# Half of the late adaLN blocks of the second stage summed by VectorE, bias rows by DMA, and half of the query and gate splits on GpSimd

## The chip, the cores and the metric

The kernel runs on one Trainium2 chip, on all 8 of its cores. Each core computes its share of the tokens (80 of them: 16 sample tokens and 64 prompt tokens) and, for attention, the keys and values of all 528 tokens it sees. Nothing is exchanged between cores. The metric is the device time in microseconds of the slowest of the 8 cores.

## What is computed

One transformer block with two attention branches and a layer of retrieved experts, in float32 (D = 2048):

```python
h = jax.nn.silu(c) @ w_ada + b_ada                 # adaLN: 6 * 2048 columns
sh1, sc1, g1, sh2, sc2, g2 = split(h, 6)
xm = _rmsnorm(x, norm_mix) * (1 + sc1) + sh1
fq, fk, fv, ff, bq, bk, bv, ga, gb = parts of xm @ w_in
ya, yb = fox attention (forget gates), band attention (relative bias)
merged = sigmoid(ga) * (ya @ w_branch_fox) + sigmoid(gb) * (yb @ w_branch_band)
x = x + g1 * (merged @ w_out)
xf = _rmsnorm(x, norm_ffn) * (1 + sc2) + sh2
x = x + g2 * _peer(xf, ...)                        # top-k of product keys, 128 experts per token
```

The condition c has two rows on a core: one for the prompt tokens, one for the sample tokens. The adaLN product is therefore 2 rows by 12,288 columns, with 2048 terms in each sum.

## The kernel before

The adaLN columns are cut into 24 blocks of 512. Blocks 0 to 7 (shift and scale of the first norm) are needed at once and fill the first stage. Blocks 8 to 23 are the "late" ones: 8 to 21 are computed in the second stage, in between other work, and written to a DRAM scratch array `ada_tokens`; 22 and 23 come in the third stage. The second stage also computes the keys and values (`kv`), the queries and the gates (`wide`), and both attentions. The third stage has the branch, output and query products and the top-k search, and after it the experts are gathered by GpSimd's indirect DMAs.

**One stream of weight tiles.** All weights pass through `WeightStream` (line 90) as tiles of 128 x 1024 floats (512 KB), in the order of a list, `plan`, into a ring of RAW = 8 buffers `weight_raw`. SyncE issues the loads (`load`, line 149): tile n waits until tile n - 8 has been used. A tile is of one of these kinds. A "whole" tile goes to TensorE as it is (adaLN weights, cached keys and values). A "split" tile is cut in two: ScalarE rounds it to fp32r (`round`, L172, into `weight_hi`), and VectorE ("dve") or GpSimd ("pool") subtracts (`subtract`, L183, into `weight_lo`); TensorE then multiplies three times. There are SPLIT = 3 pairs of hi and lo buffers. Every kv tile and every part tile is split by "pool", every wide tile by "dve". `earlier_splits` (line 445) moves split tiles ahead of up to AHEAD = 3 whole ones in the plan.

**One order for all engines.** `mix_schedule` (line 362) writes a list of steps, and TensorE, VectorE, ScalarE and GpSimd each walk the same list in order and do their part of every step. `split_limits` (line 459) says how far ahead of a step ScalarE and GpSimd (three split tiles in the second stage) and VectorE (two) may split; VectorE subtracts at the beginning of a step, ahead of that step's own work. In the second stage come four steps with the last parts of the first keys and values, then eight steps with the forget gates and the first attention, then 24 rounds (p from 2 to 7, m from 0 to 3, called here k = 0 to 23) and a tail of nine steps. A round before the change is:

- `kv` (p, m): 2 tiles, 96 matmuls (L324), which end in one of two PSUM slots; VectorE empties it (L990 to L992)
- `some_ada`: the store of a finished block, then the turn of a newly finished block, then 4 adaLN tiles in rounds 0 to 11, none in round 12 and 3 in rounds 13 to 23
- `some_wide`: 3 wide tiles in rounds 0 to 11, 2 from round 12 on
- one step of attention (`scores`, `turn_v`, `turn` or `values`); rounds 12 to 15 have a step of the sample tokens' attention too, which reads 8 cached tiles in round 12

What is left (7 adaLN tiles, 12 wide ones) is done in the tail.

**An adaLN block before.** It has 8 tiles, each with two chunks of 128 rows of weights. `multiply_tile` (line 229) multiplies with the 32 padded columns of the condition as the stationary operand (L238), chunk by chunk into the four 32-row strips of one PSUM bank, so that four such matmuls lie beside each other. At tile 2 of a late block one more matmul (L233) adds its bias row. `copy` (L250) takes the bank to SBUF, `turn` (L261) multiplies by `add_tokens`, which sums the four strips and gives each of the 80 tokens its row, `keep` (L280) copies that into the single buffer `ada_staged`, once the store before it has landed, and `store` (L287, on ScalarE's queue) writes it to DRAM.

A wide block also has 8 tiles, in one PSUM bank: after its last tile VectorE copies the bank out (L974 for queries, L979 for gates), and TensorE waits for this copy before the first tile of the next wide block.

## Time and profile before

| what | us |
|---|---|
| median of 3 runs (1579.22 to 1595.87) | 1579.28 |
| the profiled execution, device time | 1586.06 |
| span of its slowest core (6), first to last instruction | 1584.3 |
| spans of the 8 cores | 1553.6 to 1584.3 |

Spans and busy times are microseconds, means of one instruction are nanoseconds. PE is TensorE's matmuls and PEld its weight loads, DVE is VectorE, ACT ScalarE, POOL GpSimd, SP SyncE; a "q" behind the name is the engine's queue or sequencer. The slices give busy shares in tenths, PEclk the clock granted to TensorE as a share of full speed. "[4.81 <-PE psum L324]" behind an instruction means that its engine was idle for 4.81 us ahead of it, until line 324 of TensorE released it. A float32 matmul can show as two records.

### The profile page before, as it was taken

To read this page: it belongs to the slowest core of one execution; us is meant where nothing else is said; L and a number is where in the kernel's file an instruction comes from. 1 tells how busy PE (TensorE), PEld (TensorE's weight loads), DVE (VectorE), ACT (ScalarE), POOL (GpSimd) and SP (SyncE) were. 2 spreads that over 40 slices of the span, in tenths; PEclk is the share of its full clock that TensorE was granted. 3 is DMA by queue.
4 is the path that set the end of the run, shared out by engine and by line. 5 is a ranking of instruction groups with operands and counts; after the bars stand their busy time and mean duration, and the time that the engine had idled before them with its cause. 6 is when DMAs were issued, how large, how long until landed. Compare 5 with 4: busy or idle time off the path is not lost. (4 is left out here: it accounts for less than half of the span.)

```text
span 1584.3 us, 16931 instructions; the slowest of 8 cores (1553.6 to 1584.3 us)
## 1 busy us (share of the span) xinstructions
PE 1410.5 (89%) x7088; PEld 843.1 (53%) x7088; DVE 575.3 (36%) x939; ACT 267.5 (17%) x366; POOL 323.2 (20%) x240
## 2 busy tenths in 40 slices
PE   6899998999999989999979978986667667999997
PEld 4377762687777767688844323734444442222221
DVE  3244544222333322132343113696777773000002
ACT  2122333222222212122222001111111110000000
POOL 0233110122222212132201000003323322223320
PEclk9799987788999989999989999999999999999998
DMA  9999688567677775776579997889999999999995
GB/s 289 326 287 288 194 252 254 168 213 241 215 238 242 240 252 194 237 238 208 204 243 309 328 300 271 275 265 333 343 330 345 337 338 341 332 343 338 340 334 200
DMA packets 103004, 436.64 MB, mean 276 GB/s; under 512 B 15896, under 2 KB 16160, under 8 KB 81440
## 3 DMA queue, kind: packets, MB, share of 16 engines
q1 hardware_dynamic: 71136, 259.36, 50.3%
q0 software_dynamic: 23040, 167.78, 30.9%
q10 hardware_dynamic: 8752, 8.42, 1.8%
q8 instruction: 56, 0.92, 0.2%
q14 instruction: 20, 0.16, 0.0%
HBM read 429.94 MB, written 5.57 MB: 275 GB/s over the span
## 5 line engine op out<-in xcount | busy, mean ns | idle before, releaser
L183 POOL TENSOR_TENSOR weight_lo<-weight_raw,weight_hi 128x1024 fp32r<-128x1024 f32 x64 | 155.3, 2436 | 534.5 <-ACT weight_hi L172 534.4
L172 ACT ACTIVATE weight_hi<-weight_raw 128x1024 fp32r<-128x1024 f32 x160 | 169.3, 1059 | 544.0 <-PE psum L324 233.9
L1244 PE MATMUL psum<-expert_rows,group_weights 128*32 128x512 f32 x640 | 245.4, 598 | 5.7 <-DVE group_weights L1457 5.4
L1446 DVE CUSTOM_DVE_ANT_0 expert_rows<-expert_rows,psum 128x2048 f32<-128x2048 f32 x80 | 183.1, 2288 | 67.2 <-DMA expert_rows<-in_expert_u,expert_index 65.9
L1234 PE MATMUL psum<-token_hi,pick_token 128*128 128x512 f32 x320 | 135.0, 422 | 77.5 <-DVE hidden L1446 76.7
L183 DVE TENSOR_TENSOR weight_lo<-weight_raw,weight_hi 128x1024 fp32r<-128x1024 f32 x96 | 122.1, 1276 | 141.5 <-ACT weight_hi L172 141.5
L324 PE MATMUL psum<-xm_hi,weight_hi 128*128 128x264 f32 x768 | 163.0, 295 | 2.4 <-DVE value_or_pad L1041 1.2
L1244 PEld LDWEIGHTS psum<-expert_rows,group_weights 128*32 128x32 f32 x640 | 63.5, 110 | 187.2 <-issue 150.1
L324 PE MATMUL psum<-xm_lo,weight_hi 128*128 128x264 f32 x768 | 160.6, 292 | 0.0
L324 PE MATMUL psum<-xm_hi,weight_lo 128*128 128x264 f32 x768 | 160.4, 291 | 0.0
L238 PE MATMUL psum<-weight_raw,const_cond 128*32 128x512 f32 x768 | 139.1, 662 | 13.9 <-DMA weight_raw<-in_w_ada 13.9
L1498 POOL DMA_INDIRECT expert_rows<-in_expert_u,expert_index x80 | 75.1, 939 | 370.6 <-DVE expert_index L1432 206.8
L324 PEld LDWEIGHTS psum<-xm_hi,weight_hi 128*128 128x128 f32 x768 | 124.3, 197 | 7.5 <-issue 5.3
L1235 PE MATMUL psum<-token_lo,pick_token 128*128 128x512 f32 x320 | 126.5, 395 | 0.0
L1234 PEld LDWEIGHTS psum<-token_hi,pick_token 128*128 128x128 f32 x320 | 60.7, 190 | 122.7 <-DVE hidden L1446 109.5
L324 PEld LDWEIGHTS psum<-xm_lo,weight_hi 128*128 128x128 f32 x768 | 123.8, 196 | 0.0
L324 PEld LDWEIGHTS psum<-xm_hi,weight_lo 128*128 128x128 f32 x768 | 123.6, 197 | 0.0
L1498 POOL DMA_INDIRECT expert_rows<-in_expert_v,expert_index x80 | 74.9, 937 | 174.6 <-PE psum L1244 157.7
L1462 DVE COPY weight_raw<-psum 128x512 f32<-128x512 f32 x4 | 2.5, 685 | 245.9 <-PE psum L1244 245.9
L295 PE MATMUL psum<-weight_hi,xm_hi 128*80 128x512 f32 x192 | 81.4, 424 | 11.0 <-DVE weight_lo L183 7.1
L296 PE MATMUL psum<-weight_lo,xm_hi 128*80 128x512 f32 x192 | 78.5, 409 | 0.0
L297 PE MATMUL psum<-weight_hi,xm_lo 128*80 128x512 f32 x192 | 78.3, 408 | 0.0
(237 smaller groups left out, 1380.2 us busy)
## 6 DMA issues: line engine op xcount, KB each, us to landing
weight_raw<-in_w_ada SPq DMA_DIRECT2D x192, 512.0 KB, 7.8
weight_raw<-in_w_wide SPq DMA_DIRECT2D x96, 512.0 KB, 7.7
weight_raw<-in_w_kv SPq DMA_DIRECT2D x48, 512.0 KB, 6.3
weight_raw<-in_w_branch SPq DMA_DIRECT2D x32, 512.0 KB, 9.0
weight_raw<-in_w_out SPq DMA_DIRECT2D x32, 512.0 KB, 7.8
weight_raw<-in_w_peer_query SPq DMA_DIRECT2D x32, 512.0 KB, 5.0
weight_raw<-in_w_kv_first SPq DMA_DIRECT2D x16, 512.0 KB, 9.1
x_features<-in_x_features SPq DMA_DIRECT2D x4, 1056.0 KB, 12.5
```

Of the source, the lines that this page charges most:

```text
L172: act.activation(self.hi[j % SPLIT][:], self.raw[:, n % RAW], ACT.Copy).then_inc(self.rounded, 1)
L183: eng.tensor_tensor(self.lo[j % SPLIT][:], self.raw[:, n % RAW], self.hi[j % SPLIT][:].bitcast(F32), ALU.subtract).then_inc(self.divided[w ...
L238: mm = pe.matmul(bank[q * QUAD:(q + 1) * QUAD, :], self.cond_act[:, chunk, :], w[:, kk * WIDE:(kk + 1) * WIDE], start=(chunk < 4), stop=(c ...
L295: pe.matmul(out, x_hi(chunk), w_hi[:, at], start=(chunk == 0), stop=False, skip_group_check=True)
L296: pe.matmul(out, x_hi(chunk), w_lo[:, at], start=False, stop=False, skip_group_check=True)
L297: mm = pe.matmul(out, x_lo(chunk), w_hi[:, at], start=False, stop=(chunk == tiles * KPT - 1), skip_group_check=True)
L324: mm = pe.matmul(out[h][:, 0:HALF], w[:, at], x[:, chunk, h * HALF:(h + 1) * HALF], start=(chunk == 0 and j == 0), stop=(chunk == DC - 1 a ...
L1234: pe.matmul(out, one, x_hi[:, at], start=True, stop=False)
L1235: mm = pe.matmul(out, one, x_lo[:, at], start=False, stop=True)
L1244: mm = pe.matmul(c.bank(n)[g * QUAD:(g + 1) * QUAD, :], wide_w[:, t, :], rows[:, i % RING, n * WIDE:(n + 1) * WIDE], start=(t < GROUPS), s ...
L1446: dve.tensor_tensor_reduce(out=rows[:, t % RING, :], in0=rows[:, t % RING, :], in1=c.bank(4 * (t % 2), 4), scale=1.0, scalar=0.0, op0=ALU. ...
L1498: pool.indirect_dma_start(out=rows[:, i % RING, :], out_offset=None, in_=table, in_offset=bass.IndirectOffsetOnAxis(ap=idx_t[:, t:t + 1], ...
```

## The change

- Of the late blocks, those with odd numbers from 9 to 21 (`SUMMED`, seven blocks, 56 tiles) don't go to TensorE as tiles. VectorE multiplies each chunk by a column of the condition, once for the prompt row and once for the sample row, and adds it to a running sum of 128 x 512: four instructions per tile (`add_tile`), the first of each sum a tensor_scalar, all others scalar_tensor_tensor. Each waits for the one two before it.
- A summed block is turned by two matmuls instead of one: over all 128 partitions with ones in the columns of the prompt tokens, and the same for the sample tokens.
- The bias matmuls are gone. The bias row is loaded, spread over 80 partitions, into the staging buffer by ScalarE's DMA queue (`load_bias`, at the seventh tile of a block), and `keep` adds the product to it. There are two staging buffers, one for even and one for odd blocks. Blocks 22 and 23 get their bias rows by one load on SyncE's queue in the third stage.
- The wide tiles go by turns to "pool" (even tiles) and "dve" (odd tiles).
- The order is new: in a round come the stores and turns, then the first summed tiles, 2 adaLN tiles (1 from round 13 on), the wide tiles, then the other summed tiles. There are 1 and 2 summed tiles at these places in rounds 0 and 1, 1 and 1 in rounds 2 to 22, none in 23. Five adaLN tiles are left for the tail.
- Some buffers move: the forget gates' values, `ungroup`, and the block row buffers.

```diff
+SUMMED = tuple(range(ADA_FIRST + 1, ADA_LATE, 2))
+TURN_NO = {n: i for i, n in enumerate(n for n in range(ADA_BLOCKS) if n not in SUMMED)}
+SPLITTERS = ("pool", "dve")
...
@@ load
+                elif kind == "summed":
+                    sp.wait_ge(self.added, 2 * KPT * (self.count[before] + 1))
...
+    def add_tile(self, dve, n, i, turned):
+
+        j = self.summed_tiles
+        at = self.ws.summed_at[j]
+        w = self.ws.raw[:, at % RAW]
+        self.summed_tiles += 1
+        if i == 0:
+            dve.wait_ge(self.c.out_read, turned)
+        dve.wait_ge(self.ws.loaded[at % RAW], 16 * (at // RAW + 1))
+        for kk in range(KPT):
+            chunk, half = i * KPT + kk, slice(kk * WIDE, (kk + 1) * WIDE)
+            for which, sums in enumerate(self.sums):
+                done = 2 * KPT * j + 2 * kk + which
+                by = self.cond_act[:, chunk, which:which + 1]
+                if chunk == 0:
+                    dve.tensor_scalar(sums, w[:, half], by, None, ALU.mult).then_inc(self.ws.added, 1)
+                else:
+                    dve.wait_ge(self.ws.added, done - 1)
+                    dve.scalar_tensor_tensor(out=sums, in0=w[:, half], scalar=by, in1=sums, op0=ALU.mult,
+                                              op1=ALU.add).then_inc(self.ws.added, 1)
...
@@ multiply_tile
-        if i == 2 and n >= ADA_FIRST:
-            m = n - ADA_FIRST
-            pick = self.k["ident"][0:ADA_BLOCKS - ADA_FIRST, m:m + 1].broadcast_to([ADA_BLOCKS - ADA_FIRST, QUAD])
-            pe.matmul(bank[0:QUAD, :], pick, self.k["b_late"][:], start=False, stop=False, skip_group_check=True)
...
@@ turn
+        if n in SUMMED:
+            pe.wait_ge(self.ws.added, 2 * DC * (SUMMED.index(n) + 1))
+            for which, sums in enumerate(self.sums):
+                mm = pe.matmul(a[0:OWN, :], self.k["tokens_of"][which], sums, start=(which == 0), stop=(which == 1))
+            mm.then_inc(c.out_ready, 1)
+            c.count_fill()
+            return
...
@@ keep
-            if m:
-                dve.wait_ge(self.stored, 16 * m)
-            op = dve.tensor_copy(self.staged[:], a[0:OWN, :])
+            rows = self.late[:, m * WIDE:(m + 1) * WIDE] if n >= ADA_LATE else self.staged[m % 2][:]
+            if n < ADA_LATE:
+                dve.wait_ge(self.bias_in[m % 2], 16 * (m // 2 + 1))
+            else:
+                dve.wait_ge(self.late_bias_in, 16)
+            op = dve.tensor_tensor(rows, a[0:OWN, :], rows, ALU.add)
         op.then_inc(c.out_read, 1)
+
+    def load_bias(self, act, n, bias):
+
+        m = n - ADA_FIRST
+        if m >= 2:
+            act.wait_ge(self.stored[m % 2], 16 * (m // 2))
+        act.dma_start(self.staged[m % 2][:], bias[:, m * WIDE:(m + 1) * WIDE].broadcast_to([OWN, WIDE])).then_inc(self.bias_in[m % 2], 16)
...
@@ mix_schedule
+        close()
+        some("ada", ada, 2)
         some_wide(4)
-        some_ada(3)
+        some("sum", summed, 1)
...
     for p in range(2, 2 * PAIRS):
         for m in range(4):
+            step_no = 4 * (p - 2) + m
             steps.append(("kv", p, m))
-
+            close()
+            adding = 3 if step_no < 2 else 0 if step_no == 4 * (2 * PAIRS - 2) - 1 else 2
+            some("sum", summed, adding // 2)
             if p <= PAIRS:
-                some_ada(4)
+                some("ada", ada, 2)
             elif (p, m) > (PAIRS + 1, 0):
-                some_ada(3)
-            else:
-                some_ada(0)
+                some("ada", ada, 1)
             some_wide(3 if p <= PAIRS else 2)
+            some("sum", summed, adding - adding // 2)
...
-    some_ada(len(ada))
-    some_ada(0)
...
@@ mix_stage
+        ada.sums = [rstd[:, 0:WIDE], ada.rows[1][:]]
...
+                    if name == "sum":
+                        if step[1:] == (SUMMED[0], 0):
+                            dve.wait_ge(normed_ready, DC)
+                        before = [n for n in SUMMED if n < step[1]]
+                        ada.add_tile(dve, step[1], step[2], emptied["ada_turn", before[-1] if before else ADA_FIRST - 1])
...
@@ final_stage
+                sp.dma_start(ada_rows[:, early * WIDE:], inp["b_late"][:, early * WIDE:].broadcast_to(
+                    [OWN, (ADA_BLOCKS - ADA_LATE) * WIDE])).then_inc(ada.late_bias_in, 16)
...
@@ build
-            plan += [(kind, inp[array][at + i]) for i in range(n)]
+            plan += [(SPLITTERS[at % 2] if step[0] == "wide" else kind, inp[array][at + i]) for i in range(n)]
```

## Rows read from the trace of the kernel before

**Rows 1.** Spans and mean granted clock of cores 4 and 6.

```profile
core 4: 1564.3 us, clock 0.967
core 6: 1584.3 us, clock 0.947
```

**Rows 2.** The page, core 6: busy slices of TensorE, its clock, GB/s of DMA.

```profile
PE   6899998999999989999979978986667667999997
PEclk9799987788999989999989999999999999999998
GB/s 289 326 287 288 194 252 254 168 213 241 215 238 242 240 252 194 237 238 208 204 243 309 328 300 271 275 265 333 343 330 345 337 338 341 332 343 338 340 334 200
```

**Rows 3.** Windows, core 4: parts of stage two; PE busy, PEclk, DMA share, GB/s.

```profile
206.00:298.00 92.00, 83.31 (x436) 0.89 0.77 251
298.00:547.00 249.00, 244.90 (x1698) 1.00 0.65 241
547.00:778.00 231.00, 220.66 (x1558) 0.96 0.63 214
778.00:834.00 56.00, 44.51 (x270) 0.94 0.84 281
```

**Rows 4.** Groups by line and shape, core 4, rounds 0 to 11 (298 to 547 us).

```profile
L238 PE MATMUL psum<-weight_raw,const_cond 128*32 128x512 f32 x192 | 24.3, 602 | 0.0
L233 PE MATMUL psum<-const_b_late,const_ident 16*32 16x512 f32 x12 | 6.2, 599 | 0.0
L261 PE MATMUL psum<-ada_rows,const_add_tokens 128*80 128x512 f32 x12 | 6.2, 598 | 0.7 <-DVE kv_pair L992 0.7
L295 PE MATMUL psum<-weight_hi,xm_hi 128*80 128x512 f32 x72 | 29.3, 407 | 2.6 <-DVE gate_staged L979 1.8 <-DVE q_rows L974 0.8
L183 POOL TENSOR_TENSOR weight_lo<-weight_raw,weight_hi 128x1024 fp32r<-128x1024 f32 x24 | 56.9, 2392 | 195.3 <-ACT weight_hi L172 195.3
L183 DVE TENSOR_TENSOR weight_lo<-weight_raw,weight_hi 128x1024 fp32r<-128x1024 f32 x36 | 47.3, 1313 | 55.1 <-ACT weight_hi L172 55.0
```

**Rows 5.** Timeline, core 4, round 2: start, length, engine, instruction.

```profile
340.94 0.17 DVE L990 COPY kv_new<-psum 128x16 f32<-128x16 f32 x1 [3.50 <-PE psum L324]
341.00 1.06 ACT L172 ACTIVATE weight_hi<-weight_raw 128x1024 fp32r<-128x1024 f32 x1 [4.81 <-PE psum L324]
341.80 0.69 DVE L280 COPY ada_staged<-psum 80x512 f32<-80x512 f32 x1
342.40 1.21 DVE L183 TENSOR_TENSOR weight_lo<-weight_raw,weight_hi 128x1024 fp32r<-128x1024 f32 x1
344.65 0.46 PE L295 MATMUL psum<-weight_hi,xm_hi 128*80 128x512 f32 x1
346.36 1.06 ACT L172 ACTIVATE weight_hi<-weight_raw 128x1024 fp32r<-128x1024 f32 x1 [4.30 <-PE psum L297]
```

**Rows 6.** Groups, VectorE, core 4, third stage and experts.

```profile
L1356 DVE SCALAR_TENSOR_TENSOR x_norm<-x_norm,norm_cols,ada_rows 80x512 f32<-80x512 f32 x4 | 2.7, 746 | 0.0
L1479 DVE SCALAR_TENSOR_TENSOR x_norm<-x_own,final_cols,weight_raw 80x1024 f32<-80x1024 f32 x2 | 2.5, 1278 | 0.0
L1341 DVE SCALAR_TENSOR_TENSOR expert_rows<-ada_rows,expert_rows 80x2048 f32<-80x2048 f32 x1 | 2.3, 2278 | 0.0
```

**Rows 7.** Timeline, core 4: GpSimd and VectorE with two SBUF operands each.

```profile
347.50 4.74 POOL L183 TENSOR_TENSOR weight_lo<-weight_raw,weight_hi 128x1024 fp32r<-128x1024 f32 x2 [16.36 <-ACT weight_hi L172]
351.24 2.08 DVE L183 TENSOR_TENSOR weight_lo<-weight_raw,weight_hi 128x1024 fp32r<-128x1024 f32 x1
548.51 5.50 POOL L183 TENSOR_TENSOR weight_lo<-weight_raw,weight_hi 128x1024 fp32r<-128x1024 f32 x2 [10.81 <-ACT weight_hi L172]
548.78 0.68 DVE L1007 TENSOR_TENSOR cum_or_v_bias<-cum_or_v_bias,const_mask 128x512 f32<-128x512 f32 x1
```

**Rows 8.** Timeline, core 4, rounds 0, 12 and 23 end their kv; then the tail.

```profile
298.51 0.17 DVE L990 COPY kv_new<-psum 128x16 f32<-128x16 f32 x1 [3.50 <-PE psum L324]
...
547.31 0.17 DVE L990 COPY kv_new<-psum 128x16 f32<-128x16 f32 x1 [3.49 <-PE psum L324]
...
778.05 0.18 DVE L990 COPY kv_new<-psum 128x16 f32<-128x16 f32 x1 [3.49 <-PE psum L324]
...
798.59 0.69 DVE L280 COPY ada_staged<-psum 80x512 f32<-80x512 f32 x1 [6.85 <-DMA ada_tokens<-ada_staged]
...
803.36 0.71 PE L295 MATMUL psum<-weight_hi,xm_hi 128*80 128x512 f32 x1 [5.64 <-DVE weight_lo L183]
```

More of the change, by code:

```diff
@@ L207, in load_consts @@
         at += width
+    k["tokens_of"] = [k["first"][:, b:b + OWN] for b in (0, P)]
     return k
@@ new lines, in __init__, with bank, buffer @@
+        self.bias_in = [c.sem(f"ada_bias_in{b}") for b in range(2)]
+        self.late_bias_in = c.sem("ada_late_bias_in")
+    def bank(self, n):
+        return self.c.bank(4 + TURN_NO[n] % 2)
+    def buffer(self, n):
+        return self.rows[0 if ADA_FIRST <= n < ADA_LATE else n % 2]
+    def add_tile(self, dve, n, i, turned):
[17 more added lines that the diff above has]
+                                              op1=ALU.add).then_inc(self.ws.added, 1)
@@ L247, in copy @@
         dve.wait_ge(self.ws.whole_used, self.last_tile[n] + 1)
-        if n >= 2:
-            dve.wait_ge(*self.c.full_at[self.turned_slot[n - 2]])
-        dve.tensor_copy(self.rows[n % 2][:], self.c.bank(4 + n % 2)).then_inc(self.rows_ready, 1)
+        back = 1 if ADA_FIRST < n <= ADA_LATE else 2
+        if n >= back:
+            dve.wait_ge(*self.c.full_at[self.turned_slot[TURN_NO[n] - back]])
+        dve.tensor_copy(self.buffer(n)[:], self.bank(n)).then_inc(self.rows_ready, 1)
     def turn(self, pe, n):
@@ L382, in some_ada, with some @@
         turns.clear()
-        for n, i in ada[:count]:
-            steps.append(("ada", n, i))
+    def some(name, tiles, count):
+        for n, i in tiles[:count]:
+            steps.append((name, n, i))
             if i == WIDE_TILES - 1:
                 turns.append(n)
-        del ada[:count]
+        del tiles[:count]
     def some_wide(count):
@@ L406, in mix_schedule @@
         if step[0] in ("forget", "forget_turn", "scores", "turn_v"):
-            some_ada(3)
+            close()
+            some("ada", ada, 2)
+            some("sum", summed, 1)
             some_wide(2)
@@ L432, in mix_schedule @@
         steps.append(step)
-        some_ada(0)
+        close()
+        some("ada", ada, 2)
         some_wide(2)
-    some_ada(0)
+    close()
+    close()
     return steps
 def tiles_of_step(step):
-    return {"kv": 2, "ada": 1, "wide": 1, "part": 1}.get(
+    return {"kv": 2, "ada": 1, "sum": 1, "wide": 1, "part": 1}.get(
         step[0], (8, 4)[step[1]] if step[0] in ("s_scores", "s_values") else 0)
@@ L449, in earlier_splits @@
         at = len(moved)
-        if tile[0] != "whole":
-            while at and len(moved) - at < AHEAD and moved[at - 1][0] == "whole" and passed[at - 1] < SPLIT - 1:
+        if tile[0] in SPLITTERS:
+            while at and len(moved) - at < AHEAD and moved[at - 1][0] not in SPLITTERS and passed[at - 1] < SPLIT - 1:
                 at -= 1
@@ L1512, in build @@
         source = {"kv": ("w_kv", "pool"),
-                  "part": ("w_kv_first", "pool"), "ada": ("w_ada", "whole"), "wide": ("w_wide", "dve")}
+                  "part": ("w_kv_first", "pool"), "ada": ("w_ada", "whole"), "sum": ("w_ada", "summed"), "wide": ("w_wide", "dve")}
         for step in mix_schedule():
```

84 lines of the change are left out of this document (49 added, 35 removed).

## The prediction

> **What bounds the kernel now.** I first read the spans of the cores [rows 1]: 1564.3 us on core 4, 1584.3 on core 6, which ran at a lower mean clock. Then the slices of the page [rows 2]: of 40 slices of 39.6 us, the second stage (206 to 834 us on core 4, up to 851 on core 6) fills about numbers 6 to 22. There TensorE is at 9 tenths almost everywhere while the DMA moves 168 to 254 GB/s in most of them, against 330 to 345 in the experts' part. So the second stage is bound by TensorE and the stages after it by DMA. In core 6 the granted clock stays at 0.8 or less from slice 6 to 9; as this is not the case on core 4, I price with core 4 and carry the difference over.
>
> The windows of core 4 [rows 3] cut the stage in four: the first twelve steps (92 us, DMA 0.77), rounds 0 to 11 (249 us, TensorE 98% busy, DMA 0.65), rounds 12 to 23 (231 us, 96%), the tail (56 us, 79% busy, DMA 0.84). In rounds 0 to 11 TensorE waits for next to nothing: 2.6 us ahead of the wide tiles [rows 4]. Work taken off TensorE is there worth its full time, as long as nothing else becomes late.
>
> **What the change takes off TensorE.** 192 records are 48 adaLN tiles in 24.3 us: 0.51 us each, cheap since four matmuls lie beside each other. 12 records are 6 bias matmuls in 6.2 us: 1.03 each. 12 records are 6 turns: 1.03 each [rows 4]. A summed block's turn has two such matmuls, 2.06. Over the stage: 56 tiles x 0.51 = 28.4, 14 bias matmuls x 1.03 = 14.4, less 7 x 1.03 = 7.2 for the doubled turns, makes 35.6 us. By part:
>
> - first twelve steps: 8 tiles, 3 bias, 1 turn moved out: -8.2
> - rounds 0 to 11: 24 tiles (12.2), 6 bias (6.2); turns fall in rounds 0, 4, 8 (ordinary) and 0, 3, 7, 11 (summed), 11.4 instead of 6.2: -13.2
> - rounds 12 to 23: 22 tiles, 4 bias, turns 8.2 instead of 4.1: -11.1
> - tail: 2 tiles, 1 bias, 1 turn: -3.1
>
> **What it puts on VectorE and GpSimd.** scalar_tensor_tensor of 512 columns on 80 partitions: 2.7 us for four, 0.68 each [rows 6]. The new ones have 128 partitions and write over their second operand; the 2048-column row that does this takes 2278 ns, the same rate. Four per tile: 2.7 us, 56 tiles: 151 us. Off VectorE go 48 splits of 1.31 [rows 4]: 63 us. GpSimd gets them at 2.39: +115. In a round of 20.7 us (298.51 to 547.31 is 12 rounds [rows 8]) VectorE then has some 11 us of work and GpSimd 8.4: neither is full.
>
> Here a rule speaks against the change. The Trainium skill (Vector Engine (DVE) Microarchitecture Reference, Points that are easy to get wrong) states that a scalar_tensor_tensor with two SBUF sources that are not bf16 runs at half the throughput. By that rule the sums would cost VectorE twice the 151 us. The float32 rows of two SBUF operands show 1278 ns for 1024 columns and 2278 for 2048 [rows 6], about the rate of the tensor_tensor of 1024 columns (1.21 [rows 5]), so the trace does not bear it out.
>
> **The two engines exclude each other.** GpSimd's two splits from 347.50 take to 352.24. VectorE's split began at 351.24 and took 2.08 instead of 1.21: it ended 1.08 after GpSimd, as if it had run only then. The other way, a tensor_tensor of 0.68 on VectorE that began at 548.78 lies inside a pair of splits that takes 5.50 instead of 4.74 [rows 7]. So operations with two SBUF operands on these engines run one after the other. That makes 8.4 + 5.4 (two summed tiles) + 1.8 = 15.6 us of a round that can't overlap.
>
> **Where that makes TensorE wait.** Count from the end of a round's kv (340.86 in [rows 5]). VectorE's copies end at 0.95. ScalarE can round the third wide tile w2 only now, when the second kv tile leaves its buffer: ready at 1.2. Before, VectorE subtracted at 1.5 to 2.8 and TensorE, after a turn, four tiles, a bias and two wide tiles (3.8 + 2.8), wanted w2 at 6.6, in rounds without a turn at 4.8. Cover: 2 us. After the change TensorE wants it at 1.0 + 2.8 = 3.8 (5.8 after a summed turn). VectorE takes a summed tile before it gets to the wide steps: 0.95 to 3.65.
>
> - Odd rounds: w2 is VectorE's, 3.65 to 4.9: wait 1.1. Rounds 1 and 9: 2.2. Rounds 3, 7, 11, where the sum starts only after the turn is kept (2.8): 1 each, 3. Round 5: a wide block ends at w0, its copy comes at 5.6, and the next block's first tile was due at 2.4: 3.3. Together 8.5.
> - Even rounds: w2 is GpSimd's, wanted at 1.2. If VectorE keeps the port through its four operations, GpSimd ends at 6.1: wait 2.3 in rounds 2, 6, 10, 7 in all. If they alternate, w2 is ready at 4.0, but the summed tile is interrupted by three splits of 2.4 and ends at 10.9; in rounds 2 and 10 the wide block ends at w1, its copy comes at 11.6, and w2 waits 7.8; with 1.6 in round 6, 17. Rounds 0, 4, 8 have a turn first: nothing.
>
> The bounds are 15.5 and 25.5. Of these, 2.6 was there before [rows 4]. I take the middle: +18. Rounds 0 to 11: -13.2 + 18 = +5.
>
> From round 12 on there are two wide tiles, both split during kv, so VectorE may come late. A GpSimd split for the next kv ends at 4.05 and is wanted at 3.6 at the earliest: 0.1 us per round, 1. Round 12, which before had no adaLN tile and reads 8 cached tiles, gets two summed ones: 1.05 MB at 330 GB/s [rows 2], 3 us if nothing hides it, and it is a place where DMA is late. -11 + 4 = -7.
>
> First twelve steps: TensorE is 91% busy and DMA at 0.77 [rows 3]. I take half of 8.2: -4 (bounds 0 and -8). Tail: VectorE waits 6.85 us for the store of the single staging buffer, and TensorE 5.64 for VectorE's split behind it [rows 8]. With two buffers this goes. Next late is the split: six of the 12 wide tiles now cost 1.2 more on GpSimd in a chain with three buffers; I take 3.6 for three of them. -3.1 - 5.6 + 3.6 = -5 (bounds 0 and -9).
>
> Costed at nothing: bias loads (14 x 160 KB = 2.2 MB, on ScalarE's queue, at a DMA share of 0.65; each lies a round or more ahead of its keep; in the DMA-bound third stage the load for blocks 22 and 23 is 320 KB, 1 us at 330 GB/s, which I add), the keep with an addition (PSUM operand, 0.69 as before), and the third stage's two bias matmuls. SyncE's queue now waits for a summed tile eight tiles back; when that ends at 10.9 instead of 3.7, the five loads behind it come in one burst, still ahead of the next round.
>
> Sum: -4 + 5 - 7 - 5 + 1 = -10; core 6 at its lower clock saves slightly more: -11. From the profiled 1586.06 that gives 1575, a factor 0.993. The median shown is 1579.28: 1568.
>
> **Rivals.**
>
> 1. The waits stay small. VectorE's and GpSimd's work falls apart in time so that TensorE loses some 8 us, not 22. For it: round lengths vary by 2 us and each wait shifts the others out of the way. Against it: VectorE's order is fixed, and the summed tile stands ahead of the wide steps. -4 - 24 + 8 - 8 + 1 = -27: 1552.
> 2. Slower: the port. VectorE and GpSimd alternate, each summed tile takes up to 9.9 us, and the third wide tile, the copy between wide blocks or the next kv's first tile comes late in every one of rounds 0 to 11 by 3 us, and by 1 in rounds 12 to 23. 36 + 12 - 24 + 3 - 3 - 9 = +15: 1594. It decides from 1.5 us of new waiting per round on, over all 24. For it: 15.6 us of each round are exclusive [rows 7]. Against it: VectorE catches up during kv, which needs it for nothing but two splits.
> 3. The half rate. Were the sums to run at 1.36 us an instruction, a summed tile would take 2.7 us more, which goes into w2's wait in all of rounds 0 to 11: +32 on my forecast, 1600. That is the case in which the rule of the Trainium skill named above holds; three rows speak against it.
> 4. The DMA hides it. Rounds 0 to 11 move nine tiles (4.7 MB) in 20.7 us; shorter rounds want more than 241 GB/s from a ring that is released later. TensorE then waits for tiles. Rates of 340 elsewhere speak against. No gain but the tail's: 1576.
>
> **How the numbers follow.** Forecast 0.45, rivals 0.25, 0.20, 0.04, 0.06. A measurement of this kernel can tell about 1% from no change: faster means under 1563.5, slower over 1595. The forecast's own range is 1556 to 1580; the steps with the widest bounds are rounds 0 to 11 (10 us), first steps (8) and tail (9). Of its 0.45, 0.13 lie under 1563.5. Faster: 0.13 + 0.25 = 0.38. Same: 0.32 + 0.06 + 0.02 of the port's = 0.40. Slower: 0.18 + 0.04 = 0.22. I set the line for the port's 0.20 with its upper part, since the clock may fall behind each wait. The range 1545 to 1596 leaves out the best of rival 1, and the worst of rivals 2 and 3.
>
> **What would show it.** Right: the adaLN matmuls of the stage fall by half, no bias matmul is left; the scalar_tensor_tensor group shows 210 instructions whose shortest is near 0.68 and whose mean is clearly higher, since GpSimd is in between; GpSimd's mean split rises over 2.39; TensorE waits for L183's and the copies' successors in rounds 0 to 11 by 15 to 25 us; rounds 12 to 23 are shorter by some 7 us; no wait for `ada_staged`'s store is left. Wrong: rounds 0 to 11 shorter than before (rival 1), waits over 36 us there (rival 2), a shortest sum of 1.1 us or more (rival 3), or TensorE waiting for `in_w_ada` and `in_w_wide` (rival 4).

## The result, and the profile after

The changed kernel takes 1624.55 us (median of 5 runs, 1606.58 to 1688.12) against 1579.22 beside it (1573.87 to 1595.87); the ratio of the undisturbed runs is 1.0227, 95% interval 1.017 to 1.0283. It is slower by 2.3%, which would make 1615 us out of 1579; the prediction said 1568 us and left off at 1596. Some executions have all cores of one die at a lower clock: ratios leave these out, and of e1 to e4, in which cores 0 to 3 ran at a mean of 0.90 to 0.93, only cores 4 to 7 are read and no ratio is given.

Spans of all cores after the change (the profiled slowest core is 0):

```profile
core 0: 1622.7 us, clock 0.930
...
core 4: 1610.9 us, clock 0.950
...
core 6: 1613.0 us, clock 0.950
```

Core 4 went from 1564.3 [rows 1] to 1610.9: 46.6 us. Its windows, cut where VectorE's first copy of a round's kv (now L1062) begins, as in the table below them; the columns are, after the stretch and its length, busy us (and records) of PE, PEld, DVE, ACT and POOL, then PEclk, DMA share and GB/s:

```profile
206.00:298.00 92.00, 69.19 (x375) 44.20 (x373) 56.35 (x75) 26.23 (x27) 35.33 (x12) 0.91 0.83 249
298.00:575.00 277.00, 246.82 (x1587) 194.31 (x1588) 168.41 (x197) 65.64 (x66) 125.29 (x42) 0.93 0.73 217
575.00:720.00 145.00, 115.22 (x757) 88.77 (x755) 71.22 (x91) 24.13 (x27) 41.78 (x15) 0.86 0.56 183
720.00:822.00 102.00, 101.73 (x723) 87.26 (x720) 88.45 (x88) 25.82 (x26) 48.31 (x18) 1.00 0.68 233
822.00:878.00 56.00, 48.86 (x267) 24.61 (x266) 21.63 (x34) 15.48 (x17) 19.94 (x9) 0.97 0.94 305
```

The lengths between those copies on core 4, before and after, and what the prediction had. The stage ends with its last copy to `mixer_out`, the third stage with the first gather of the experts:

| part | before | after | difference | predicted |
|---|---|---|---|---|
| to the end of round 0's kv | 298.5 | 297.7 | -0.8 | -4 |
| rounds 0 to 11 | 248.8 | 278.2 | +29.4 | +5 |
| rounds 12 to 16 (with the sample tokens' attention) | 122.4 | 143.8 | +21.4 | -7 for 12 to 23 |
| rounds 17 to 22 | 108.3 | 102.4 | -5.9 | (in the -7) |
| round 23's kv to the end of the stage | 53.9 | 50.0 | -3.9 | -5 |
| third stage | 213.9 | 217.0 | +3.1 | +1 |
| experts | 518.5 | 521.8 | +3.3 | 0 |

All eight cores agree on the two large ones: after the change rounds 0 to 11 take 276.7 to 279.2 us on each (before: 248.8 on six cores, 257 on cores 6 and 7, whose clock was lower for a part of them), rounds 12 to 16 136.5 to 143.8 (before: 116.5 to 123.9). So there are two losses, about 29 and 21 us, and the second lies where a gain was forecast.

Of rounds 0 to 11 the windows tell more. Before, TensorE was busy for 244.9 of 249 us at clock 1.00 [rows 3]; now for 246.8 of 277 at 0.93. Its idle time rose by 26.1 us (4.1 to 30.2). Its busy time should have fallen by the 13.2 taken off, to 231.7; it is 15.1 above that. So the 28.0 us that the window grew are -13.2 + 26.1 + 15.1: less work, more waits, and 15.1 us more for the work that is left, at a lower clock. These are the groups by line that answer to [rows 4]; core 4, 298 to 575 us:

```profile
L347 PE MATMUL psum<-weight_hi,xm_hi 128*80 128x512 f32 x72 | 32.4, 451 | 28.1 <-DVE gate_staged L1051 9.4 <-POOL weight_lo L192 8.7 <-DVE q_rows L1046 6.6
L274 PE MATMUL psum<-weight_raw,const_cond 128*32 128x512 f32 x96 | 13.4, 605 | 0.0
L192 POOL TENSOR_TENSOR weight_lo<-weight_raw,weight_hi 128x1024 fp32r<-128x1024 f32 x42 | 125.3, 3002 | 163.8 <-ACT weight_hi L181 163.8
L262 DVE SCALAR_TENSOR_TENSOR x_rstd<-weight_raw,const_cond,x_rstd 128x512 f32<-128x512 f32 x48 | 62.6, 1305 | 0.0
```

The adaLN records are halved and no bias matmul is left. L347 (L295 before) waited 2.6 us and now waits 28.1. GpSimd's mean split is 3.00 us instead of 2.39, and a sum of VectorE means 1.31 where it writes `x_rstd`. The view of one line's instructions, with min, median and max, shows what these means are made of (core 4, whole span):

```profile
L262 DVE SCALAR_TENSOR_TENSOR x_rstd<-weight_raw,const_cond,x_rstd x105: 729/743/2898, 189.0 to 817.2; 128x512 f32<-128x512 f32 x105
L262 DVE SCALAR_TENSOR_TENSOR ada_rows<-weight_raw,const_cond,ada_rows x105: 732/743/2912, 191.9 to 817.9; 128x512 f32<-128x512 f32 x105
L192 POOL TENSOR_TENSOR weight_lo<-weight_raw,weight_hi x112: 2337/2682/9010, 64.4 to 859.7; 128x1024 fp32r<-128x1024 f32 x112
```

The median sum is the undisturbed 0.74, the longest 2.9: 24 of the 96 sums of rounds 0 to 11 last over 2 us and have one of GpSimd's splits in them, none has two. A split lasts up to 9.0 us, so VectorE delays GpSimd too. The two ways look different. The timeline of round 2 (core 4) shows the first:

```profile
340.50 0.74 DVE L262 SCALAR_TENSOR_TENSOR x_rstd<-weight_raw,const_cond,x_rstd 128x512 f32<-128x512 f32 x1
...
340.92 8.09 POOL L192 TENSOR_TENSOR weight_lo<-weight_raw,weight_hi 128x1024 fp32r<-128x1024 f32 x3 [7.72 <-ACT weight_hi L181]
...
341.16 2.90 DVE L262 SCALAR_TENSOR_TENSOR ada_rows<-weight_raw,const_cond,ada_rows 128x512 f32<-128x512 f32 x1
342.99 0.39 PE L348 MATMUL psum<-weight_lo,xm_hi 128*80 128x512 f32 x1
343.22 0.40 PE L349 MATMUL psum<-weight_hi,xm_lo 128*80 128x512 f32 x1
...
343.98 2.83 DVE L262 SCALAR_TENSOR_TENSOR x_rstd<-weight_raw,const_cond,x_rstd 128x512 f32<-128x512 f32 x1
346.73 2.82 DVE L262 SCALAR_TENSOR_TENSOR ada_rows<-weight_raw,const_cond,ada_rows 128x512 f32<-128x512 f32 x1
349.48 0.68 DVE L1046 TENSOR_SCALAR q_rows<-psum 80x512 f32<-80x512 f32 x1
...
350.21 0.72 PE L347 MATMUL psum<-weight_hi,xm_hi 128*80 128x512 f32 x1 [6.59 <-DVE q_rows L1046]
350.73 0.63 PE L348 MATMUL psum<-weight_lo,xm_hi 128*80 128x512 f32 x1
...
351.15 0.63 PE L349 MATMUL psum<-weight_hi,xm_lo 128*80 128x512 f32 x1
```

The first sum runs alone. Then GpSimd has three splits queued, and each of the next three sums lasts one split longer: here the engines take turns, one instruction each. A summed tile takes 9.0 us from 340.50 instead of 2.7, the copy between two query blocks (L1046) stands behind it, and TensorE, through with its block, waits 6.59 us. Round 10 has the same wait of 6.59 us, ahead of a gate block.

In rounds 4 and 8 it is the other way round. Round 4, core 4: GpSimd's split of the third wide tile, the eight sums that VectorE has queued at that point (two lines of the view with min, median and max, and their first and last start), and TensorE:

```profile
390.21 7.85 POOL L192 TENSOR_TENSOR weight_lo<-weight_raw,weight_hi 128x1024 fp32r<-128x1024 f32 x1 [8.58 <-ACT weight_hi L181]
L262 DVE SCALAR_TENSOR_TENSOR x_rstd<-weight_raw,const_cond,x_rstd x4: 737/741/744, 390.5 to 394.5; 128x512 f32<-128x512 f32 x4
L262 DVE SCALAR_TENSOR_TENSOR ada_rows<-weight_raw,const_cond,ada_rows x4: 741/741/741, 391.1 to 395.1; 128x512 f32<-128x512 f32 x4
398.11 0.71 PE L347 MATMUL psum<-weight_hi,xm_hi 128*80 128x512 f32 x1 [4.37 <-POOL weight_lo L192]
```

None of the eight sums is delayed, and the split, begun ahead of the first of them, takes 7.85 us instead of 2.4: it was kept out until the last had ended. TensorE waits 4.37 us for it, in round 8 once more. On each core four to six splits take 5.1 to 9.2 us in this way. What decides between the two ways isn't shown. Of the 28.1 us ahead of L347, 16.0 are waits for copies behind sums (rounds 2, 5 and 10), 8.7 for the splits that were kept out, 3.4 for VectorE's own splits. Rounds 4 and 8 grew most, from 22.1 us to 27.9 to 29.4 on the eight cores.

What TensorE does behind a wait runs at about half speed: from L348 to L349 it is 0.42 us now, 0.23 ahead of the wait of round 2. Five windows on core 4, at the waits of 6.59, 4.37, 2.79, 4.37 and 6.59 us that end at 350.21, 398.11, 422.75, 489.31 and 538.60 (PE alone, then PEclk, DMA share and GB/s):

```profile
348.50:354.50 6.00, 4.29 (x14) 0.50 0.59 230
397.00:405.50 8.50, 7.39 (x15) 0.50 0.96 244
424.00:426.50 2.50, 2.50 (x7) 0.50 1.02 418
489.00:498.00 9.00, 8.69 (x21) 0.50 0.79 222
536.50:542.50 6.00, 3.90 (x12) 0.50 0.43 132
```

A clock of 0.50 is 1.2 GHz. The clock records of this core have 37.5 us at this level in rounds 0 to 11, all of it in five stretches at these five waits; before, there was none, the clock of the whole stretch was 1.00 [rows 3].

Rounds 12 to 16 have the same pattern with another victim. The waits of TensorE, summed by what it waited for (575 to 720 us, core 4; total, times, longest):

```profile
PE psum L376 <- DVE cum_or_v_bias L1087: 8.7, 1, 8.7
PE psum L821 <- DVE prob_t L1091: 8.0, 1, 8.0
PE psum L780 <- ACT prob L901: 5.3, 1, 5.3
PE psum L834 <- DMA weight_raw<-in_fox_v: 5.2, 3, 2.9
```

and the timeline ahead of the first of them:

```profile
615.14 8.09 POOL L192 TENSOR_TENSOR weight_lo<-weight_raw,weight_hi 128x1024 fp32r<-128x1024 f32 x3 [15.73 <-ACT weight_hi L181]
615.38 2.90 DVE L262 SCALAR_TENSOR_TENSOR ada_rows<-weight_raw,const_cond,ada_rows 128x512 f32<-128x512 f32 x1
618.20 2.83 DVE L262 SCALAR_TENSOR_TENSOR x_rstd<-weight_raw,const_cond,x_rstd 128x512 f32<-128x512 f32 x1
...
620.96 2.82 DVE L262 SCALAR_TENSOR_TENSOR ada_rows<-weight_raw,const_cond,ada_rows 128x512 f32<-128x512 f32 x1
623.71 0.68 DVE L1051 COPY gate_staged<-psum 80x512 f32<-80x512 f32 x1
...
624.31 0.73 DVE L262 SCALAR_TENSOR_TENSOR x_rstd<-weight_raw,const_cond,x_rstd 128x512 f32<-128x512 f32 x1
...
626.95 1.27 DVE L1087 COPY cum_or_v_bias<-psum 128x512 f32<-128x512 f32 x2
...
628.28 0.81 PE L376 MATMUL psum<-xm_hi,weight_hi 128*128 128x264 f32 x2 [8.72 <-DVE cum_or_v_bias L1087]
```

From round 12 on VectorE has no third wide tile to serve, but it has attention's copies (L1087, L1091), and both summed tiles of the round stand ahead of them. In round 13 three cut-up sums, the gate's copy and four more sums delay L1087 until 626.95, and the next kv needs the PSUM slot that it empties; in round 14 L1091 comes late in the same way. The idle time in this stretch is 29.8 us of 145; before, in 547 to 670, it was 10.3 of 123, and the mean clock fell from 0.93 to 0.86. Rounds 17 to 22 have the same order without the steps of the sample tokens, and they lose nothing.

### The profile page after: what moved, and what is told of

Its sections match the earlier page's. It is cut to its first block and busy times, and to the rows that moved or that the text cites. A ratio compares the mean times of both kernels' runs of the same rounds, so it can differ in the third digit from the quotient of the medians.

```text
span 1622.7 us, 16727 instructions; the slowest of 8 cores (1597.3 to 1622.7 us)
## 1 busy us (share of the span) xinstructions
PE 1396.5 (86%) x6846; PEld 845.4 (52%) x6846; DVE 785.0 (48%) x1108; ACT 267.3 (16%) x366; POOL 482.1 (30%) x288
## 5 line engine op out<-in xcount | busy, mean ns | idle before, releaser
L192 POOL TENSOR_TENSOR weight_lo<-weight_raw,weight_hi 128x1024 fp32r<-128x1024 f32 x112 | 314.3, 2822 | 455.5 <-ACT weight_hi L181 455.4
L1310 PE MATMUL psum<-token_hi,pick_token 128*128 128x512 f32 x320 | 136.5, 427 | 76.8 <-DVE hidden L1523 76.0
L262 DVE SCALAR_TENSOR_TENSOR ada_rows<-weight_raw,const_cond,ada_rows 128x512 f32<-128x512 f32 x105 | 142.0, 1352 | 0.0
L262 DVE SCALAR_TENSOR_TENSOR x_rstd<-weight_raw,const_cond,x_rstd 128x512 f32<-128x512 f32 x105 | 133.4, 1270 | 0.3 <-DMA weight_raw<-in_w_ada 0.3
L274 PE MATMUL psum<-weight_raw,const_cond 128*32 128x512 f32 x544 | 108.6, 680 | 15.9 <-DMA weight_raw<-in_w_ada 15.7
L347 PE MATMUL psum<-weight_hi,xm_hi 128*80 128x512 f32 x192 | 83.5, 435 | 32.0 <-DVE gate_staged L1051 10.0
L192 DVE TENSOR_TENSOR weight_lo<-weight_raw,weight_hi 128x1024 fp32r<-128x1024 f32 x48 | 60.6, 1263 | 71.7 <-ACT weight_hi L181 71.7
(243 smaller groups left out, 1564.3 us busy)
```

The source lines that it names most:

```text
L192: eng.tensor_tensor(self.lo[j % SPLIT][:], self.raw[:, n % RAW], self.hi[j % SPLIT][:].bitcast(F32), ALU.subtract).then_inc(self.divided[w ...
L262: dve.scalar_tensor_tensor(out=sums, in0=w[:, half], scalar=by, in1=sums, op0=ALU.mult, op1=ALU.add).then_inc(self.ws.added, 1)
L274: mm = pe.matmul(bank[q * QUAD:(q + 1) * QUAD, :], self.cond_act[:, chunk, :], w[:, kk * WIDE:(kk + 1) * WIDE], start=(chunk < 4), stop=(c ...
L347: pe.matmul(out, x_hi(chunk), w_hi[:, at], start=(chunk == 0), stop=False, skip_group_check=True)
L1310: pe.matmul(out, one, x_hi[:, at], start=True, stop=False)
```

## The experiments

Two theories stood at first. **Port**: GpSimd's splits between VectorE's sums make everything behind them late. **Load**: it is the amount of VectorE's new work (151 us in the stage) and its place in the order. The kernels ran on three chips: e1 to e4 on one, e5 to e8 on another, e9 to e11 on a third. Lengths of rounds are compared across them, ratios only with the kernel before on the same chip.

**e1: the wide splits back on VectorE.** GpSimd loses 48 splits, VectorE gets 63 us more work.

```diff
-            plan += [(SPLITTERS[at % 2] if step[0] == "wide" else kind, inp[array][at + i]) for i in range(n)]
+            plan += [(kind, inp[array][at + i]) for i in range(n)]
```

> The kernel after, with all wide splits on VectorE again (GpSimd splits only the kv tiles). The port theory: a GpSimd split of 2.4 us gets in after each sum of 0.68 us as long as GpSimd has splits waiting; with two splits a round instead of 3.5 fewer of them lie inside a summed tile, so rounds 0 to 11 shorten from 278 us to some 262 although VectorE has 61 us more work, and the ratio to the kernel before falls from 1.023 to 1.005 to 1.015. The load theory (the waits come from VectorE's plain amount of work and from its order): VectorE gets 61 us more, so rounds 0 to 11 get longer than 278 us and the ratio is 1.03 or more.

Rounds 0 to 11 took 251.6 to 254.4 us instead of 277 to 279, rounds 12 to 16 131 to 141 instead of 137 to 144, with VectorE busier (180 us instead of 168 in rounds 0 to 11). That is below the 262 expected, and the load theory wanted over 278. So of the 29 us some 24 go with the GpSimd splits of wide tiles, although VectorE has more to do. The window of rounds 0 to 11 on core 4:

```profile
291.00:545.00 254.00, 238.42 (x1595) 191.89 (x1594) 180.29 (x216) 65.81 (x66) 76.78 (x24) 0.98 0.80 240
```

The clock is back at 0.98, TensorE busy for 238.4 instead of 246.8: with most of the waits most of the lower clock went too.

**e2: only the half of the wide splits on GpSimd,** nothing else of the change.

```diff
-            plan += [(kind, inp[array][at + i]) for i in range(n)]
+            plan += [(("pool", "dve")[at % 2] if step[0] == "wide" else kind, inp[array][at + i]) for i in range(n)]
```

> The kernel before, with only the even wide tiles moved to GpSimd. The port theory: VectorE has no series of operations with two SBUF operands, so nothing is cut up; GpSimd's split is ready 3.6 us after the kv where TensorE wants it at 4.8 or later: ratio 1.00 (0.997 to 1.004), rounds 0 to 11 within 2 us of 249. A rival, that GpSimd's split is too slow for a ring of three buffers by itself: rounds 0 to 11 at 260 us and a ratio of 1.01.

248.8 us in rounds 0 to 11 on all four cores and 108.3 in 17 to 22, as before to a tenth, and 118 to 124 in 12 to 16, as before too. A GpSimd split of 2.4 us is hidden as long as VectorE has no operations to be delayed. Neither part alone costs what both cost together.

**e3 and e10: only the bias rows by DMA,** with two staging buffers; nothing is summed, and the wide splits and the order are put back to those of before.

```diff
-SUMMED = tuple(range(ADA_FIRST + 1, ADA_LATE, 2))
+SUMMED = ()
...
```

> The kernel after without summed blocks and with the schedule and the wide splits of the kernel before: what stays is the bias by DMA and the two staging buffers. By the rows of before 14 bias matmuls of 1.03 us go and the wait for the store in the tail (5.6 us): 20 us less, ratio 0.987 (0.983 to 0.992). If the work taken off TensorE were hidden anyway (by DMA), the ratio would be 0.996 or more.

Rounds 0 to 11 took 242.3 us on all four cores: 6.5 less, about the six matmuls of 1.03 [rows 4]. Rounds 17 to 22 went from 108.3 to 106.3, the tail (53 to 57) stayed. The expected end of the tail's stall did not come. It only changed its name, as the timeline of core 5 shows:

```profile
770.71 0.69 DVE L325 TENSOR_TENSOR ada_staged<-psum,ada_staged 80x512 f32<-80x512 f32 x1 [6.17 <-DMA ada_staged<-in_b_late]
...
775.49 0.71 PE L347 MATMUL psum<-weight_hi,xm_hi 128*80 128x512 f32 x1 [4.95 <-DVE weight_lo L192]
```

In place of 6.85 us for the store [rows 8] VectorE waits 6.17 for the bias row's load, which is issued at a block's seventh tile, and seven adaLN tiles stand in one burst here. The changed kernel has five, spread over the tail.

The same kernel was run once more, for a ratio:

> The kernel of e3_only_bias_by_dma once more, for a ratio: it had none. Six bias matmuls at 1.03 us in rounds 0 to 11, three in the first steps, five later make 14.4 us at most; e3 showed 6.5 in rounds 0 to 11, 2 in rounds 17 to 22, little in the tail. Expected 0.990 to 0.994 of before, 8 to 14 us.

1.0010 (0.9977 to 1.0043): no gain that can be measured. The profile shows 242.2 us in rounds 0 to 11 on cores 2 and 3 and 250.6 to 251.2 on the six others, where the granted clock stays at 0.81 into these rounds; round 12's first copy comes at 548 to 555 us on the eight cores, which lies inside the 536 to 564 of before. The expectation of 8 to 14 us fell. On cores 6 and 7 of the kernel before the clock stayed at 0.81 into these rounds too; why it did so on more cores here isn't shown.

**e4: both summed tiles of a round behind the wide ones.**

```diff
-            some("sum", summed, adding // 2)
...
-            some("sum", summed, adding - adding // 2)
+            some("sum", summed, adding)
```

> The kernel after with both summed tiles of a round behind the wide tiles. Port theory: the third wide tile and the copy between wide blocks are no longer behind a cut-up summed tile, the waits of rounds 2, 5 and 10 (6.6 us and more) go; rounds 0 to 11 fall from 278 us to 250 to 260, but the copies of the attention steps come later, so rounds 12 to 16 (141 us before this edit) stay or grow. Ratio 1.005 to 1.015. The load theory: the same work in another place, rounds 0 to 11 stay above 270.

Rounds 0 to 11: 250 to 261. Rounds 12 to 16: 138 to 142, as slow as in the changed kernel, with the same waits (9.0 for L1086, which is L1087 there, and 8.0 for prob_t on core 4). Rounds 2 and 10, in which the engines took turns ahead of a copy between wide blocks, are down to 18.2 to 18.5 us (25.7 to 26.9 in the changed kernel); the 4.37 us for the split that is kept out are still there in round 4 on all four cores and in round 8 on two of them. The first loss is thus one of port and order together: either cured alone takes most of it away. The second isn't touched by moving the sums behind the wide tiles, as they still stand ahead of attention.

**e5: all splits of the second stage's kv and wide tiles on VectorE.** No GpSimd split is left beside a sum of the rounds; VectorE has the most work of all versions.

```diff
-            plan += [(SPLITTERS[at % 2] if step[0] == "wide" else kind, inp[array][at + i]) for i in range(n)]
+            plan += [("dve" if step[0] in ("wide", "kv") else kind, inp[array][at + i]) for i in range(n)]
```

> The kernel after with all splits of the second stage's kv and wide tiles on VectorE; GpSimd has only the part tiles and nothing to do from round 0 on. Port theory: no summed tile is interrupted any more (each sum 0.74 us, means of 1.3 us fall to 0.75), so rounds 0 to 11, on a core whose clock is at 1.0, take 245 to 262 us instead of 278, although VectorE now has some 60 us more work than in e1. Load theory: the most work of all on VectorE, rounds 0 to 11 above 278 us.

Ratio 1.0072 (1.0041 to 1.0103); rounds 0 to 11 255 to 262, rounds 12 to 16 138 to 150, 17 to 22 104 to 111. The sums are never cut up:

```profile
L262 DVE SCALAR_TENSOR_TENSOR x_rstd<-weight_raw,const_cond,x_rstd x105: 729/743/752, 190.5 to 789.4; 128x512 f32<-128x512 f32 x105
```

The longest of 105 takes 0.752 us, where with GpSimd beside it one took 2.898. In rounds 12 to 16 the loss stays at 20 us all the same, but it is made of other waits: on core 4 TensorE waits 4.7 us for L1087 and 3.9 for L1091 instead of 8.7 and 8.0, and 10.4 for L901's `prob` and 8.3 for tiles of `in_fox_v` instead of 5.3 and 5.2. VectorE does kv's splits here as well, so this run doesn't tell what the port costs in these rounds.

**e6: reductions in the place of the sums.** Each multiply-add of 512 columns becomes a reduction over the same 512 columns of weights, with one SBUF operand; the sums of the seven blocks are left out.

```diff
-                    dve.scalar_tensor_tensor(out=sums, in0=w[:, half], scalar=by, in1=sums, op0=ALU.mult,
-                                              op1=ALU.add).then_inc(self.ws.added, 1)
+                    dve.tensor_reduce(sums[:, 0:1], w[:, half], AX.X, ALU.max).then_inc(self.ws.added, 1)
```

> The kernel after, each scalar_tensor_tensor of the sums replaced by a tensor_reduce over the same 512 columns (the sums are left out): the same number of instructions in the same places with the same waits and about the same length (0.7 us), but only one SBUF operand. Port theory: GpSimd's splits no longer get in between; a summed tile takes 2.8 us everywhere, rounds 0 to 11 fall from 278 us to 240 to 252 and rounds 12 to 16 from 141 to 120 to 128. Load theory (VectorE's work and order alone): rounds 0 to 11 stay at 278 us within 4.

Ratio 0.9865 (0.9808 to 0.9921, two runs of this kernel). The order, the number of instructions and the GpSimd splits are the changed kernel's; the second SBUF operand is gone, and the output is one column wide. The group of core 4, 298 to 550 us:

```profile
L262 DVE TENSOR_REDUCE x_rstd<-weight_raw 128x1 f32<-128x512 f32 x47 | 31.7, 674 | 0.0
```

The mean is 0.67 us: none is delayed. Rounds 0 to 11 took 251 to 260, on six of the eight cores more than the expected 240 to 252: the clock was at 0.81 for 86 to 180 us of them on each core, with TensorE idle for only 5 to 9 us. Rounds 12 to 16 took 119 to 129, 17 to 22 102 to 105. In rounds 12 to 16 of core 4 the waits for the two copies are 2.6 and 1.1 us. VectorE's instructions are within a tenth as long as the undisturbed sums, and yet the kernel is faster than before by 1.3%: the length and number of VectorE's added instructions, at their places, are not the cause without the exclusion. The Trainium skill states the same of both (SBUF — State Buffer, Who interferes with whom): a VectorE instruction with two SBUF inputs contends with a GpSimd instruction that reads SBUF, a tensor_reduce on trn2 never does. The trace agrees: 2.90 against 0.67.

**e7: no summed tile in rounds 12 to 16,** three or four a round in 17 to 22 instead of two.

```diff
-            adding = 3 if step_no < 2 else 0 if step_no == 4 * (2 * PAIRS - 2) - 1 else 2
+            adding = 3 if step_no < 2 else 2 if step_no < 12 else 0 if step_no < 17 or step_no == 23 else 3 if step_no < 19 else 4
```

> The kernel after with no summed tile in rounds 12 to 16, where the sample tokens' attention is, and 3 or 4 instead of 2 a round in rounds 17 to 22. If the 19 us that rounds 12 to 16 lost are copies of attention steps behind summed tiles, these rounds fall from 141 us to 115 to 120 (below the 122.6 of the kernel before, as adaLN work is gone). If they are lost to the clock or to the loads of cached tiles, they stay above 132. Rounds 17 to 22 have room: up to 6 us more than the 102 of the kernel after.

Rounds 12 to 16 fell to 107 to 116, under the 117 to 124 of before: the second loss is that of the sums there. But rounds 17 to 22 rose from 102 to 120 to 137, where at most 108 was expected; two summed tiles fit in such a round, three or four don't. Ratio 1.0139 (1.0078 to 1.0201, two runs).

**e9: in rounds 12 to 23 the same sums, behind the step of attention.** e4, e5 and e7 left two readings of the second loss: the copies' place in VectorE's queue, or the amount of work in these rounds.

```diff
-            some("sum", summed, adding // 2)
+            if p <= PAIRS:
+                some("sum", summed, adding // 2)
...
-            some("sum", summed, adding - adding // 2)
+            if p <= PAIRS:
+                some("sum", summed, adding - adding // 2)
...
                 steps += [("s_back", 0), ("pad", 1)]
+            if p > PAIRS:
+                some("sum", summed, adding)
```

> The changed kernel; from round 12 on both summed tiles of a round stand behind the step of attention instead of one ahead of the adaLN tiles and one ahead of attention. Rounds 0 to 11 are as in the changed kernel: 277 to 282 us in both theories. If rounds 12 to 16 lose 20 us because the copies of attention (L1087, L1091) are queued behind cut-up sums on VectorE, they come down to 118 to 128 us (before 117 to 123, changed 136 to 144). If it is the mere amount of exclusive work in these rounds, or the tiles' late release, they stay over 134. Rounds 17 to 22: 102 to 106 in both. Time 0.985 to 0.995 of the changed kernel in the first case, its own in the second; against before 1.007 to 1.014 or 1.022.

Rounds 12 to 16: 114 to 118 us on the four cores with a clock of 0.93 or more there, 123 to 128 on the four at 0.77 to 0.79 (137 to 144 in the changed kernel), rounds 17 to 22 102 to 103, rounds 0 to 11 277 to 282. Ratio to before 1.0116 (1.0061 to 1.0172), so about half of the 2.3% is gone. Same instructions, same splits, another place in the queue. What TensorE waited for in the stretch (core 6, 563 to 679 us) is

```profile
PE psum L792 <- DMA weight_raw<-in_fox_k: 3.0, 1, 3.0
PE psum L838 <- DMA weight_raw<-in_fox_v: 2.2, 1, 2.2
PE psum L784 <- ACT prob L905: 2.0, 1, 2.0
PE psum L376 <- DVE value_or_pad L1117: 1.2, 1, 1.2
PE psum L376 <- DVE cum_or_v_bias L1091: 0.5, 1, 0.5
```

(L1091 is the L1087 of the changed kernel.) The 8.7 us for cum_or_v_bias are 0.5, and the 8.0 for prob_t are gone.

**e8 and e11: a version for use.** Bias rows by DMA as in e3; only two blocks summed, 19 and 21, in rounds 17 to 22, behind the wide tiles; one adaLN tile a round there; all wide splits on VectorE. Rounds 0 to 16 and their order are those of before.

```diff
-SUMMED = tuple(range(ADA_FIRST + 1, ADA_LATE, 2))
+SUMMED = (19, 21)
...
+            elif (p, m) > (PAIRS + 2, 0):
+                some_ada(1)
...
+            if (p, m) > (PAIRS + 2, 0):
+                some_sum(3 if m in ((1, 2) if p == PAIRS + 2 else (0, 1)) else 2)
```

> The kernel of e3 with two blocks (16 tiles) summed by VectorE in rounds 17 to 22 only, behind the wide tiles, all wide splits on VectorE. In the kernel after these rounds were the only ones to gain (108.3 to 102). Expected: 106.3 to 101 in these rounds, the rest as in e3, so 4 to 6 us below e3 and a ratio to the kernel before of 0.983 to 0.988. If sums cost as much here as in rounds 0 to 11, it is 3 us or more slower than e3.

> The kernel of e8_bias_dma_two_sums once more, on the same chip as e3's: bias rows by DMA, and blocks 19 and 21 summed behind the wide tiles in rounds 17 to 22. If the sums cost nothing there (PE saves 16 tiles at 0.51 us, less two doubled turns, 6 us) it is 0.984 to 0.990 of before and 2 to 7 us ahead of e10; if they disturb the rounds, it is no faster than e10.

e8 gave 0.9877 (0.9818 to 0.9935) from three runs, e11, the same kernel on another chip (e10's, not e3's) with eight, 0.9948 (0.9903 to 0.9993): median 1576.46 beside 1584.98, and beside 1586.98 of e10. Rounds 17 to 22 are 102.2 us there against 106.3 in e10 (twelve adaLN tiles fewer at 0.51 make 6.1, less a doubled turn or two of 1.03; 4.1 measured), the tail 46 to 49 against 53 to 56. It is the fastest kernel with the whole result here, ahead of before by half a per cent to a whole one.

## Why the prediction was wrong, point by point

- **Right: what is taken off TensorE.** The adaLN records are halved and the bias matmuls gone; where nothing is late, the full saving shows (e3's 6.5 us in rounds 0 to 11). Rounds 17 to 22, with VectorE's sums in them, are shorter by 5.9.
- **Right: the price of a sum.** The forecast took 0.68; the median is 0.743. Rival 3 is out. The rule on half throughput that the forecast named (the Trainium skill, Vector Engine (DVE) Microarchitecture Reference, Points that are easy to get wrong) would by estimate make it near twice that; the trace, with 0.743, doesn't bear it out.
- **Wrong in size: the waits of rounds 0 to 11.** "I take the middle: +18" between 15.5 (VectorE keeps the port) and 25.5 (they alternate). The first step of the failure is here: [rows 7] showed exclusion, not who comes next, and there was no reason for the middle. The trace shows both ways. Where the engines take turns the forecast's sizes were near: 6.59 us each in rounds 2 and 10 (7.8), 2.79 in round 5 (3.3). But "Rounds 0, 4, 8 have a turn first: nothing" is wrong: in rounds 4 and 8 VectorE ran eight sums in a row, not four, the split was kept out, and TensorE waited 4.37 us each. Together the waits ahead of the wide tiles are 28.1 us, over the upper bound of 25.5. All idle time of the stretch rose by 26.1 instead of 18: 8 us of the miss.
- **Missing: the clock behind the waits.** The term was not in the sum at all; it stood in a remark on rival 2. It is the larger part: TensorE's remaining work took 15.1 us longer at a mean of 0.93. That matmuls follow each other at 0.42 instead of 0.23 after a wait of 6.6 us is in the timeline, the clock of 0.50 at each of the five waits in the windows; that the clock returns when the waits go is in e1 (0.98). The two together turn +5 into about +28.
- **Wrong: "From round 12 on [...] VectorE may come late."** The forecast followed only the wide tiles and kv's splits and priced this at 0.1 us per round. That holds in rounds 17 to 22. In rounds 12 to 16 attention's copies are queued behind two summed tiles, and the part is 21.4 us longer on core 4, where it was to be a little shorter. e9 shows that it goes when the place in the queue is changed, e6 that it is small, 119 to 129 us, when the port is left out and the place kept: like the first loss it takes both. This miss is one of structure: the question "what is queued behind the added work" was asked for the wide steps only.
- **Wrong: round 12's loads.** 3 us were put down for two more tiles there, but TensorE waited for its cached tiles (in_fox_k) 1.8 us instead of 4.6. For those of round 15 (in_fox_v) it waited 5.2 instead of 2.1; together that is nothing beside the copies.
- **First steps.** -4 was taken, -0.8 came on core 4 (and +1.3 in the mean of the eight): VectorE's copy of prob_t, with sums ahead of it, keeps TensorE waiting for 9.97 us at 281.34, which is the same mechanism again (9.8 to 10.0 on cores 4 to 6, 2.9 to 3.7 on the others, where on core 0 no split came in between). On core 4 the price was within the bounds given (0 to -8), in the mean it wasn't, and the mechanism wasn't named.
- **Tail: right in size (-3.9 against -5), wrong in its reason, so by luck.** Two staging buffers don't cure the stall (e3). TensorE's wait of 5 us there is gone where fewer adaLN tiles are left for the tail, in the changed kernel and in e11 (five each, spread in the one and in one burst in the other); which of their differences from e3 cures it, no run separates.
- **Of the rivals** the port (2) came nearest. It was priced with alternation alone, 3 us a round and no clock, 1594; the median is 30 above, the time by the ratio 21. It was given 0.20. Rival 4 is out: TensorE doesn't wait for in_w_ada or in_w_wide.
- **Third stage and experts:** +3.1 and +3.3 on core 4. In the mean of eight cores the third stage is 1.4 longer, about the 1 forecast; no run tests whether by its reason. The experts are 4.2 longer in that mean; in e5 to e9 that part was 516 to 521, so it isn't a fixed part of the change, and its cause stays open.

Even in e1 rounds 0 to 11 take 254 us, where the saved matmuls alone would give 236. By its window the idle time is 15.6 us, 11.5 more than before, and the busy time 238.4, 6.7 more than the 231.7 left: two thirds waits, one third clock. In e5 it is 7.0 and 16.2 on core 4 (11.1 idle, 247.9 busy of 259), with the clock at 0.81 for 118 us. What brings on the 0.81, and why it comes at other times on other cores, stays open.

## What to carry to other kernels

Work moved from a full engine to a half-empty one is free only if nothing stands behind it: go through the receiving engine's own order, step by step, in every kind of round, and name the instruction behind each added one and who waits for it. Adding two-operand SBUF work to VectorE and to GpSimd at once can cost far more than each alone (rounds 0 to 11 change by 0 in e2, by 3 to 6 us in e1, by 29 with both). And price a wait of TensorE with the clock that falls behind it: here the slower work afterwards cost more than half of the waits again.

## What the runs showed of the hardware

- With instructions queued on both engines, VectorE and GpSimd exclude each other on operations with two SBUF operands, in two ways. Mostly they take turns: 54 to 60 of a core's 210 sums of 0.74 us become 2.2 to 2.9, each with one split of 2.4 in it. But VectorE can also run its whole chain first: four to six splits on each core took 5.1 to 9.2 us, one of them 7.85 behind eight sums in a row.
- tensor_reduce with one SBUF operand is not delayed (0.67 us, e6).
- After a wait of 6.6 us TensorE's next matmuls came every 0.42 instead of 0.23 us, and at each of the five waits of 2.8 to 6.6 us in rounds 0 to 11 the granted clock fell to 0.50 (1.2 GHz), 37.5 us in all.
- The granted clock also stood at 0.81 without such waits: for 86 to 180 us of rounds 0 to 11 in e6, where TensorE was idle for 5 to 9 us of 251 to 260.
- 6.5 us saved on TensorE in rounds 0 to 11, on each core that had its full clock there (e3), made no shorter kernel (e10: 1.0010): on six of its eight cores a part of these rounds ran at 0.81.
